# Packed weight units, norms in three stages, and DMA transposes from the fourth tile on, in a two-layer trunk on eight cores

**Trace summary.** The page is one execution under the profiler, slowest core; times in us unless marked ns, Lnnn a source line. Parts: engine busy times, 40 slices in busy tenths (PEclk is TensorE's granted clock), DMA queues, the critical chain, the costliest instruction groups (busy, mean ns, idle before and its releaser), DMA issues.

```text
span 2915.3 us, 39596 instructions; the slowest of 8 cores (2906.2 to 2915.3 us)
## 1 busy us (share of the span) xinstructions
PE 2690.1 (92%) x13650; PEld 1284.7 (44%) x13650; DVE 1571.4 (54%) x2360; ACT 781.9 (27%) x1313; POOL 325.4 (11%) x529
## 2 busy tenths in 40 slices
PE   5899977999997799999999999999999999999688
PEld 3466633444443344444444444444444444444243
DVE  3421396864366535485536845377254955369422
ACT  3331213222132222323213222233223222231221
POOL 3111112111021010100101010001101001010000
PEclk9999998999998899999999999999999999999899
DMA  9559999986499885644445345444445344433332
GB/s 227 87 123 140 152 206 195 144 159 178 151 208 207 190 223 194 193 156 148 182 150 188 128 151 180 163 153 163 148 175 183 140 147 178 152 145 144 131 116 109
DMA packets 158164, 474.10 MB, mean 163 GB/s; under 512 B 9200, under 2 KB 103920, under 8 KB 124816
## 3 DMA queue, kind: packets, MB, share of 16 engines
q1 hardware_dynamic: 56928, 362.06, 35.2%
q0 software_dynamic: 101040, 109.50, 24.5%
HBM read 500.29 MB, written 63.96 MB: 194 GB/s over the span
## 4 chain that ended last, share of the span: by engine, by line
PE 80%; DVE 6%; DMA 5%; issue 5%; ACT 2%; POOL 1%; DVEq 0%; SPq 0%; ACTq 0%; POOLq 0%
PE ps L361 79%; DMA sb_wr<-w_up 3%; DVE sb_acc L857 2%; DMA sb_wr<-w_in 1%; PE ps L431 1%; DVE sb_Fall L883 1%; DMA kept<-sb_wr 1%; ACT sb_hA L434 1%; DVE sb_pb L875 1%; POOL sb_rsd L405 1%; DVE sb_Fall L879 0%; DVE sb_acc L853 0%; DVE sb_h L720 0%; ACT sb_hnt L415 0%; DVE sb_hnt L419 0%
## 5 line engine op out<-in xcount | busy, mean ns | idle before, releaser
L361 PE MATMUL ps<-sb_hA,sb_wr 128*128 128x512 bf16 (+1 forms) x4480 | 891.7, 362 | 40.3 <-ACT sb_hA L434 36.5
L361 PE MATMUL ps<-sb_hB,sb_wr 128*128 128x512 bf16 x3200 | 721.6, 387 | 69.5 <-DMA sb_wr<-w_up 33.0
L857 DVE SCALAR_TENSOR_TENSOR sb_acc<-sb_hc,sb_cw,sb_acc 128x512 f32<-128x512 bf16 x960 | 660.8, 751 | 0.0
L361 PEld LDWEIGHTS ps<-sb_hA,sb_wr 128*128 128x128 bf16 x4480 | 442.7, 99 | 483.2 <-issue 71.0
L361 PE MATMUL ps<-sb_wr,sb_actT 128*128 128x512 bf16 (+1 forms) x2812 | 619.7, 380 | 8.2 <-DMA sb_wr<-w_in 8.2
L361 PEld LDWEIGHTS ps<-sb_hB,sb_wr 128*128 128x128 bf16 x3200 | 315.5, 99 | 459.6 <-issue 106.5
L747 DVE TENSOR_TENSOR sb_actT<-ps,sb_Fall 128x512 bf16<-128x512 f32 (+1 forms) x366 | 242.4, 662 | 416.1 <-PE ps L361 391.8
L745 ACT ACTIVATE sb_Fall<-ps 128x512 f32<-128x512 f32 (+1 forms) x374 | 214.5, 573 | 909.7 <-PE ps L361 740.8
L720 DVE TENSOR_TENSOR sb_h<-ps,sb_h 128x512 f32<-128x512 f32 (+1 forms) x260 | 166.0, 686 | 500.2 <-PE ps L361 500.1
L361 PEld LDWEIGHTS ps<-sb_wr,sb_actT 128*128 128x128 bf16 (+1 forms) x2812 | 272.6, 98 | 345.6 <-issue 25.1
L415 ACT ACTIVATE sb_hnt<-sb_h 128x1024 bf16<-128x1024 f32 (+1 forms) x163 | 170.7, 1056 | 279.3 <-DVE sb_h L720 274.9
(11 more groups left out here) (96 smaller groups left out, 1043.5 us busy)
## 6 DMA issues: line engine op xcount, KB each, us to landing
sb_wr<-kept SPq DMA_DIRECT2D x221, 1024.0 KB, 5.8
sb_wr<-kept SPq DMA_DIRECT2D x48, 896.0 KB, 4.6
kept<-sb_wr SPq DMA_DIRECT2D x38, 1024.0 KB, 11.3
sb_g<-grow SPq DMA_DIRECT2D x40, 512.0 KB, 7.5
sb_wr<-w_in POOLq DMA_DIRECT2D x18, 1024.0 KB, 18.5
sb_wr<-w_gate POOLq DMA_DIRECT2D x18, 1024.0 KB, 15.1
sb_wr<-w_up POOLq DMA_DIRECT2D x18, 1024.0 KB, 15.1
sb_h<-x SPq DMA_DIRECT2D x33, 512.0 KB, 9.5
```

Source lines behind the costliest of these rows:

```text
L361: P.pe(lambda e: e.matmul(out, lhsT, rhs, start=start, stop=stop), reads=reads, writes=[("ps", bank)])
L857: P.dve(lambda e: e.scalar_tensor_tensor(out=at, in0=src, scalar=col, in1=at, op0=ALU.mult, op1=ALU.add), reads=[("hc", c), "cw", ("acc", ...
```

**Old kernel.**

| | value |
|---|---|
| profiled execution, its own time | 2916.9 us |
| span of its slowest core (cores 2906.2 to 2915.3) | 2915.3 us |
| PE busy | 2690.1 us (92%), 13650 matmul instructions |
| DVE / ACT / POOL busy | 1571.4 / 781.9 / 325.4 us |
| chain that ended last | PE 80%, DVE 6%, DMA 5%, issue 5%, ACT 2% |
| DMA queues, share of 16 engines | hardware (SP) 362.06 MB, 35.2%; software (GpSimd) 109.50 MB, 24.5% |
| granted clock, mean of each core | 0.967 to 0.969 |

**Reference program.**

```python
def reference(x, ...):
    h = x
    for layer in range(2):
        hn = rmsnorm(h, norm_mix_g[layer])
        if layer == 0:
            z = hn @ even_w_in                       # (B, S, 1536)
            za = gelu(z[..., :1024])
            u, v = za[..., :512], za[..., 512:]
            ya = mixer_a(u, v, ...)   # u * (W_s layernorm(v) + b), W_s 128x128 per head, over 128 positions
            yb = mixer_b(z[..., 1024:], w_pool, scale)   # trailing means (2, 4, 8, 16) minus identity, linear
            h = h + concat([ya, yb]) @ even_w_out    # 1024 x 1024
        else:
            z = hn @ odd_w_in                        # (B, S, 2560)
            yc = mixer_c(z[..., :512], z[..., 512:1024], ...)  # GLU, causal conv of 31 taps, layernorm, silu
            yd = mixer_d(z[..., 1024:1536], z[..., 1536:2048], z[..., 2048:], w_dw)  # B * conv3(C * x)
            h = h + concat([yc, yd]) @ odd_w_out     # 1024 x 1024
        hf = rmsnorm(h, norm_ffn_g[layer])
        h = h + (silu(hf @ w_gate[layer]) * (hf @ w_up[layer])) @ w_down[layer]   # 1024 x 2816, back
    return rmsnorm(h, final_norm_g)
```

**Modification.**

- Every weight unit lies ready in DRAM as one float32 block of 128 x 4096 (`w_units`), instead of being cut out of the weight matrices by rows of 512 or 256 columns. Which use of a unit is stored as a bf16 copy is spread over uses 0 to 3. JOINT is 1 instead of 2.
- A norm has three stages: square, scale, transpose. They are called one after the other for successive blocks, and the transposes of several norms are placed inside the projections that follow.
- From tile 3 on the transpose is one DMA transpose per 128 rows on the SP queue, straight into `hA` or `hB`, except for the norm `gi` 3 of the last tile.
- The output projections take both halves of a block in turn. The convolution's taps start after two of the four channel groups. At the start all loads but the first are held until the first block's transpose. In the last two tiles the layer norm of mixer C and the output of the tile before the last are moved.

```diff
-JOINT = 2
+JOINT = 1
...
@@ -165,11 +185,22 @@
 
 def _keep_use(u):
 
-    if u == ("kn", "in1") + u[2:] or u == ("kn", "out1") + u[2:]:
+    if u[1] in ("in0", "out0"):
+        return 1 if u[1] == "in0" else 0
+    if u[1] == "out1":
         return 2
-    if u[1] in ("in0", "out0") or (u[1] in ("gate", "up") and u[2] == 0 and u[3] < JOINT * 512):
-        return 0
-    return 1
+    if u[1] == "in1":
+        return 2 if u[3] < 1024 else 3
+    if u[0] == "down":
+        if u[1] == 0:
+            return 1 + u[2]
+        return {0: 1, 8: 2, 15: 3}[u[3]]
+    if u[0] == "gu":
+        return 1 + u[1]
+    j = u[3] // 512
+    if u[2] == 0:
+        return 0 if j < JOINT else 1 + j % 2
+    return 1 + (2 * j + (u[1] == "up")) % 3
 
 
 def _build(tpc, order, seen):
...
-    w_gate_d = din("w_gate", [2, D, DFF])
-    w_up_d = din("w_up", [2, D, DFF])
...
             P.dma("sp", lambda e, d=wring[s][:, 0:total], a=kept[u][0]: e.dma_start(out=d, in_=a.ap()), f"l{s}",
                   reads=[("kept", u)], writes=[("w", s, 0), ("w", s, 1)])
             return
...
+        P.dma("pool", lambda e, d=wring[s][:, 0:total], a=w_d.ap()[UNIT_AT[u]][:, 0:total]: e.dma_start(out=d, in_=a),
+              f"w{s}", writes=[("w", s, 0), ("w", s, 1)])
+
+    hold = []
 
     def lookahead():
-        while issued[0] < released[0] + NSLOT:
+        while not hold and issued[0] < released[0] + NSLOT:
             issue_load(issued[0])
             issued[0] += 1
...
+        return [("hnt", s)] if s < NHN else [("pb", 0), ("pb", 1)]
+
+    def norm_square(hap, keys, np_, slot=None):
...
         P.act(lambda e: e.activation(out=junk[0:np_, :], in_=hap, func=AF.Square, scale=1.0 / 32,
                                      accum_out=rsd[0:np_, 8 + r:9 + r]),
-              reads=keys, writes=[("hnt", s), ("ss", r)])
+              reads=keys, writes=hnkeys(s) + [("ss", r)])
...
-        P.dve(lambda e: e.scalar_tensor_tensor(out=dst if dst is not None else junk[0:np_, :], in0=hap,
+        return s, r
...
+    def by_dma(t, gi):
+        return 3 <= t and (gi < 3 or t + 1 < NT)
+
+    def dma_transpose(s, dsts):
+        (ap, c0, n, keys), = dsts
+        P.dma("sp", lambda e: e.dma_start_transpose(out=ap, in_=hnt[s][0:128, :]), f"t{s}", reads=hnkeys(s), writes=keys)
...
+            if by_dma(t, gi):
+                def scale(hap=hap, keys=keys, np_=np_, box=box, dst=dst):
+                    norm_scale(hap, keys, np_, gs, box[0], box[1])
+                    dma_transpose(box[0], dst)
+
+                def trans():
+                    pass
+            todo.append((square, scale, trans))
         return todo
 
...
+    def split_norm(t, gi):
+
+        todo = norm_tasks(t, gi)
+        for k in range(2):
+            for x in todo:
+                x[k]()
...
+        return [x[2] for x in todo]
+
+    def staged(todo):
+
+        at = [0]
+
+        def step():
+            i = at[0]
+            at[0] += 1
+            for k in range(3):
+                if 0 <= i - k < len(todo):
+                    todo[i - k][k]()
+        return step
...
@@ -703,17 +756,24 @@
     def emix_keys(t, b):
         return gatekeys(t, b) + [poolkey(t, g) for g in range(4)]
 
...
+            views.append((view, wk))
+        return views
+
     def out_even(ts, before=None, after=None):
-        for half in range(2):
-            (view,), wk = use(("kn", "out0", None, half * 512, 512))
-            for t in ts:
-                if half == 0 and before is not None:
-                    before(t)
-                for b in blocks_of(t):
+        views = both_halves("out0")
+        for t in ts:
+            if before is not None:
+                before(t)
+            for b in blocks_of(t):
+                for half, (view, wk) in enumerate(views):
                     out_block(t, b, half, view, wk, emix(t), ecols(t, b), emix_keys(t, b))
-                if half == 1 and after is not None:
-                    after(t)
-            done()
+                if after is not None:
+                    after(t, b)
+        done(2)
 
     def add_residual(t, b, half, bk, np_):
...
@@ -823,13 +881,31 @@
             if bg:
                 bg.pop(0)()
 
-    def in_odd(t, np_cx=4):
...
             for c in range(4):
                 P.act(lambda e, c=c: e.activation(out=hc[:, c, 0:32], in_=hc[:, c, T:W], func=AF.Copy),
                       reads=[("hc", c)], writes=[("hc", c)])
...
+                                                            op0=ALU.mult, op1=ALU.add),
+                                  reads=[("hc", c), "cw", "cvec"], writes=[("acc", c)])
+                        else:
+                            P.dve(lambda e: e.scalar_tensor_tensor(out=at, in0=src, scalar=col, in1=at,
+                                                                   op0=ALU.mult, op1=ALU.add),
+                                  reads=[("hc", c), "cw", ("acc", c)], writes=[("acc", c)])
+                    bg.append(tap)
...
@@ -842,23 +918,10 @@
...
-            for c in range(4):
-                def tap(c=c, j=j):
-                    at = acc[:, c, :]
-                    col = cw[:, c * CK + j:c * CK + j + 1]
...
@@ -886,14 +949,18 @@
                     reads=[("pb", r), "dw", kF(c)], writes=[kF(c)])
...
                   reads=[("pb", r)], writes=[("pcar", c)])
-            pump(np_cx)
+            pump(rate[1])
+            if c > 1 and late:
...
@@ -964,21 +1032,28 @@
     issue_load(0)
     issued[0] = 1
...
-    cload(avec[:], avec_d.ap(), "avec")
-    cload(Fp[8][:, 0:512], wsT_d.ap(), kF(8))
-    cload(Fp[9][:, 0:128], maskT_d.ap(), kF(9))
-    cload(Fp[7][:, 0:512], bsbc_d.ap(), kF(7))
-    cload(cw[:], cw_d.ap(), "cw")
-    cload(dw[:], dw_d.ap(), "dw")
-    cload(cvec[:], cvec_d.ap(), "cvec")
-    load_tile(1)
-    prefetch_g()
-    flush_g()
+    hold.append(1)
+
+    def start_rest():
+        hold.clear()
+        for dst, src, key in ((wpool, wpool_d, "wpool"), (pgen, pgen_d, "pgen"), (pfirst, pfirst_d, "pfirst"),
+                              (pprev, pprev_d, "pprev")):
...
+        if t == 1 and b < 2:
+            step1[0]()
+        step1[t]()
 
     out_even([0, 1], before_out, after_out)
+    step1[1]()
+    prefetch_g()
+    pre = [x[2] for x in norm1[1][3:]]
 
     def first_hook(t, fc):
-        if t == 0 and pre:
+        if t == 0 and pre and fc > 0:
             pre.pop(0)()
...
     ffn_down(0, 0, 0)
-    todo = []
     tasks = norm_tasks(0, 2)
 
...
 
     for i in range(NT):
@@ -1068,29 +1148,28 @@
             ln_rest()
             ffn_down(i + 1, 0, 1)
             todo = split_norm(i + 1, 2)
-            out_odd(i)
-            run(todo)
+
+            def after_odd(b):
+                if b < 3:
+                    todo.pop(0)()
+                if b == 2:
+                    run(todo)
+            out_odd(i, after_odd)
             if i + 2 < NT:
                 load_tile(i + 2)
-            todo = split_norm(i, 3)
-            in_odd(i + 1)
-            run(todo)
+            in_odd(i + 1, (3, 1, 1), split_norm(i, 3))
         else:
-            ln_rest()
-            final_out(i - 1)
-            tasks = norm_tasks(i, 3)
-
-            def last_odd(b):
-                tasks[b][0]()
-                if b > 0:
-                    tasks[b - 1][1]()
-            out_odd(i, last_odd)
-            tasks[-1][1]()
+            step3 = staged(norm_tasks(i, 3))
+            out_odd(i, lambda b: step3())
+            step3()
+            step3()
             prefetch_g()
         pre = []
 
         def hook(t, fc):
             pump(3 if i + 2 < NT else 4)
+            if i + 1 == NT and fc == 3:
+                final_out(i - 1)
             if i + 2 < NT and fc == 8:
                 pre.extend(split_norm(i + 2, 0))
             if fc >= 16 and pre:
@@ -1107,13 +1186,18 @@
             ffn_down(i, 1, 0, mid=mid)
             out_even([i + 2])
             todo = split_norm(i + 2, 1)
-            ffn_down(i, 1, 1)
-            run(todo)
+
+            def mid1(pi):
+                if pi == 0:
+                    todo.pop(0)()
+                elif pi == 1:
+                    run(todo)
+            ffn_down(i, 1, 1, mid=mid1)
             final_out(i)
         elif nxt:
             ffn_down(i, 1, 0, mid=lambda pi: pump(len(bg)))
             ln_copies()
...
@@ -1197,14 +1281,26 @@
     cvec = np.concatenate([chunkvec(np.asarray(c_b_dw, f)[0]), chunkvec(np.asarray(c_ln_g, f)[0]),
                            chunkvec(np.asarray(c_ln_b, f)[0])], axis=1)
...
+
+    w_units = np.zeros((len(UNITS), 128, SLOT), f)
+    for i, u in enumerate(UNITS):
+        if u[0] == "kn":
+            w = gate[u[2]] if u[1] == "gate" else up[u[2]] if u[1] == "up" else named[u[1]]
+            w_units[i] = rows(w[:, u[3]:u[3] + u[4]])
+        elif u[0] == "gu":
+            w_units[i] = np.concatenate([rows(gate[u[1]][:, 2560:]), rows(up[u[1]][:, 2560:])], axis=1)
+        else:
```

(168 more changed lines are left out.)

70 lines of the change are left out of this document (43 added, 27 removed).

**Effect.** The kernel now needs 5.4% less time.

The changed kernel takes 2764.12 us (median of 10 runs; the kernel before 2922.44 us in its 10), and the ratio of the two is 0.9457, with a 95% interval of 0.9434 to 0.9481. By the ratio, that is 0.0543 x 2917.43 = 158 us less than before. The profiled execution took 2752.69 us, with a span of 2751.2 us on its slowest core (before 2915.3 us), and a granted clock of 0.984 to 0.988 on the eight cores (before 0.967 to 0.969). In some runs of both kernels the cores of one or both halves of the chip had a lower granted clock and took longer; they are left out of the ratio but not of the two medians, and the other eight runs of the changed kernel have a median of 2758.0 us.

What follows compares the result with a forecast made beforehand. The prediction took the kernel to be bound by TensorE almost everywhere. Its terms summed to 114 us off, less 10 us set against them, leaving about 104 us: 2813 us, range 2765 to 2870.

Steps and rivals of the forecast that it cites:

- waits for the copies into hA: PE waits for transposed rows, 36.5 us in 14 waits; 15 us to go, since a transfer may leave its own wait.
- the terms for waits: Savings claimed: copies into hA 15 us, w_up 20, scaled rows 12, layer norm L930 16, start perhaps 8.
- the 10 us set against them: Cost put on norms whose rows are needed within some 10 us, with more float32 loads and DMA transposes in the weight queue.
- 76 transposes: Tiles 3 to 7: 76 of 131 transposes of normed rows leave PE, about 0.56 us each, 43 us.
- shorter waits for the scaled rows: Staged norms were to take 12 of the 36.1 us that PE spent waiting on scaled rows.
- packed units and spread copies: Packed weight units and copies spread over tiles 1 to 3 were to take 20 of 33.0 us of w_up waits.
- The tail: Computing the layer norm inside the last down projection was to give the 16.0 us wait of L930.
- held loads: At the start, where PE idles 34 of the first 60 us, holding loads was to give perhaps 8 us.
- The rival: One DMA transpose holds the queue some 15 us, weight loads fall behind, ending near 3015 us; slower by over 0.3%: 0.07.

**Why the prediction had the direction and not the size.**

The prediction was 2813 us, 104 us less than before, with a range of 2765 to 2870; the kernel came out at 2764 us, 158 us less by the ratio and just under the range. The direction was right, and the places where time would go were mostly right. Two steps of the sum failed, each by about 32 us: it gave the reduced clock behind the waits nothing, and it gave all waits together 61 us where 93 us went. The main cause of the gain is that PE no longer stops, and then slows down, around the norms of each tile, and that it does fewer of their transposes. A steady tile went from 337.9 to 317 us, and its window from 340.31 to 349.16 us of PE busy in 350 at a clock of 1.00. Either part of the change does this by itself. With only the DMA transposes put into the kernel before it took 2819.6 us, ratio 0.9658, and 317.2 us per steady tile. With everything but the DMA transposes it took 2781.5 us, with PE idle for 131.5 us and at a clock of 0.985, the same as with them (131.9 us and 0.985): so in the changed kernel placing the norms is enough for the waits and the clock, and the transfers only take work from PE.

- **The clock was left out of the sum.** This is the first step that failed. Every wait was priced at its own length. But a wait of 2.78 us for the copied rows was followed by microseconds partly at 1.2 GHz (a granted clock of 0.62 and 10 matmuls in 3 us, against 20 in 4 us at 1.00). Time at 1.2 GHz fell from 192 to 83 us, and two groups of 7680 equal matmuls became 32.3 us shorter. PE's busy time at half clock fell from 126 to 55 us, and half of that difference is 35 us. No term stood for it.
- **The waits were undersized.** This is the second. The prediction took 15 of the 36.5 us of waits for the copies into hA, because a transfer might leave a wait of its own. They went to nothing, and the transfers left 2.6 us. The waits for mixO at the end of the odd projection, 25.9 us, were not in the rows and not in the sum; 3.0 us remain. With the convolution's taps fed as before the kernel took 2759.8 us and these waits stayed away, so the earlier taps aren't the cause. With the transposes back on PE 3.0 us remain too, so placing the norms removes them; DMA transposes alone leave 9.6 us. One wait of 11.9 us ahead of a layer norm, also not in the sum, went as well and stays away with the transposes on PE; what removed it is open. All idle time of PE fell by 93.3 us, where the terms for waits, less the 10 us set against them, made 61.
- **PE's own work was near.** 43 us were forecast for 76 transposes; the transposes' group has 38.7 us less. With the transposes put back into the changed kernel, PE was busy for 31.3 us more, so there one costs 0.41 us and not 0.56. The feared cost of the transfers, 10 us, was 2.6 us of waits.
- **The terms overlap.** Staged norms and DMA transposes were added as separate gains. With PE transposes put back into the changed kernel, it took 2781.5 us, 21 us more by the ratios and 31 us by the spans, where DMA transposes alone gave 100 us. Placing the norms inside the projections already takes 13 us off a steady tile, DMA transposes alone take 20.7, and both together 21. The 12 us that the prediction gave to shorter waits for the scaled rows didn't come: 36.1 us before, 35.4 after. They shrank in the tail (15.0 to 3.7 us) and grew at the start.
- **Weights: the size was near, the reason half right.** 20 us were given to packed units and spread copies. Undoing both cost 25 us by the ratios. Storing the copies as before while the units stay packed gave 2787.6 us in one run, no better than undoing both, so spreading the stores is what helps, as far as one run shows: 52 us less up to the end of tile 1, and about 17 us given back in tile 2, where more float32 loads now run. That is why tile 2 shows +1.3 us in spite of the norms' new places. With the stores as before, GpSimd waited 171.1 us in tile 1 for slots that were still being stored, against 68.8 us, and PE 26.5 us for float32 weights, against 8.9; that this is the whole cause wasn't isolated.
- **The tail** was priced at 16 us, for the wait of the layer norm's output. Putting the layer norm and the output of tile 6 back cost 22.8 us there: that wait is 15.7 us against 2.7, and the waits for scaled rows are 6.9 us longer (10.6 against 3.7).
- **The start**: 8 us were hoped for from held loads; PE busy in the first 60 us rose by 1.3 us only.
- **The rival** was a DMA transpose that holds the queue for 15 us. It didn't happen: the median from issue to landing is 4.2 us (below), and PE waited for them 2.6 us in all.

The Trainium skill, "VectorE: DVE Perf Modes", in the section on the three transpose paths, has a 128 x 128 bf16 block at 390 ns on TensorE and 1309 ns by DMA. The trace's eight such blocks land in 3.0 us at least, 4.2 us in the median, so faster than eight times that figure; and it agrees that TensorE is the quicker of the two, as 32 blocks took 1.95 us there in the kernel before, though that is 0.06 us each and not 390 ns. These durations didn't decide which is the better choice. In a kernel that PE bounds, the transfer won by the 21 us above, since PE has less to do and waited only 2.6 us for it.

**What to carry to other kernels.**

Where PE is as busy as here (92% before), price a short PE wait with the reduced clock behind it: compare equal matmuls at either clock, and sum the gaps of every kind per tile, not only the largest rows of the list. Two changes that fill the same gap don't add; the floor of a tile (here 316.5 us at clock 1.00) bounds what both can give. One-time stores that crowd the first tiles may be worth spreading, but look at the tile that they move to.

**What the runs showed of the hardware.**

A DMA transpose of 128 x 1024 bf16 from SBUF to SBUF; the instructions of the changed kernel on the SP queue (issue time in ns min/median/max, first and last start), and the time to their landing:

```profile
L453 SPq DMA_TRANSPOSE sb_hA<-sb_hnt x60: 1231/1252/20777, 905.4 to 2442.6; - x60
L453 SPq DMA_TRANSPOSE sb_hB<-sb_hnt x16: 1255/1864/9876, 1498.2 to 2456.3; - x16
...
DMA to landing us min/median/max: 3.0/4.2/25.4
```

It costs the DMA engines more than its bytes. The SP queue's row between 2200 and 2550 us, before:

```profile
q1 hardware_dynamic: 8208, 54.01, 42.8%
```

and after:

```profile
q1 hardware_dynamic: 24829, 58.16, 50.8%
```

Before, a MB took 0.428 x 350 / 54.01 = 2.8 us of all 16 engines. The 4.15 MB more are nearly the 4.19 MB of the 16 transposes of that stretch (the other loads differ a little). They took 0.08 x 350 = 28 us, or 6.7 us per MB by this estimate, 2.4 times as much, in about 1040 packets each. The Trainium skill, "Advanced Engine Details and Errata", section X-Bar Transpose (TRN2), says that "TRN2 transpose DMAs are as fast as regular DMAs"; here the measurement decides, and for these SBUF to SBUF transfers it says otherwise. It cost no time there: PE was busy in 349.16 of these 350 us, at a DMA share of 0.53.

Packing the float32 units cut the packets of the GpSimd queue from 101040 for 109.50 MB to 22752 for 140.96 MB, while its time per MB fell only from 0.245 x 2915 / 109.50 = 6.5 us to 0.300 x 2751 / 140.96 = 5.9 us: most of the cost of these casting loads did not come from the number of packets. These MB count what is written, mostly bf16, and the weights are read as float32, twice the bytes: the HBM reads of the page rose from 500.29 to 532.79 MB. Per MB read, that is an estimated 3 us, near the 2.8 us of the plain loads above.
